# Hybrid encoder block on 8 cores: two turns by TensorE, later down weights, x on the GpSimd queue

## The chip, the cores and the metric

One Trainium2 chip, all 8 cores, the same program on each; a core computes 2 of the 16 sequences. The time of a run is the device time of the slowest core in microseconds (us); the median of several runs counts. The profile and the trace are of one execution. TensorE, VectorE, ScalarE, GpSimd and SyncE appear as PE, DVE, ACT, POOL and SP (PEld is TensorE's weight load).

## The reference, cut to what is computed

```
a = rmsnorm(h, g_mix);  z = a @ w_in                    # (B, S, 1792)
q, k, v, zu, zv = split(z)
attn_o = windowed_gqa(q, k, v, sink)                    # keys within 128 tokens, ALiBi, sinks
sgu_o = gelu(zu) * (w_s @ layernorm(gelu(zv)) + b_s)    # per chunk of 128 tokens
merged = concat(rmsnorm(attn_o, g_attn_out), rmsnorm(sgu_o, g_sgu_out))
h = h + merged @ w_out
c = rmsnorm(h, g_ffn);  gate, val = split(c @ w_up)     # 2816 columns each
h = h + (gelu(dwconv3(gate)) * val) @ w_down
h = h + (p @ w_ple_proj) * sigmoid(rmsnorm(h, g_ple) @ w_ple_gate)
out = rmsnorm(h, g_final)
```

x is (16, 2048, 1024) in fp32. Weights and the transposed copies of x and p are read in fp32 and cast to bf16 by GpSimd's DMAs.

## The kernel before

A core has 4096 tokens: 32 blocks of 128, 16 pairs of blocks, 16 windows of 256 (a window is a pair in stage 2). The list of jobs that `order()` returns is the program of every engine: each engine walks it, does its own part of each job, in this order, and waits on semaphores for the others. So what stands earlier in the list holds back, on the same engine, what stands later.

Stage 1 mixes tokens. For a pair i: KV(i) and Q(i) project xT, STATS(i) takes the sums of squares of the two x blocks (ScalarE) and makes 1/rms and small diagonal matrices of it (GpSimd), which RB(i) spreads with TensorE. For a block n: SC (scores) with the exponential on ScalarE, MASK, PV, NORM_ATT; UVZ, LN_A, LN_B, MIX, NORM_SGU. The two NORM jobs leave the block's merged rows in `mrg` (bf16; counted by `aos_done` and `sgs_done`). T(n) turns them into `mT` with a DMA transpose that SyncE issues (L1083). OUT(n) multiplies `mT` by `wout` (L557), VectorE adds x (L832), STORE_H(n) stores the sum to `hmid`.

Stage 2 is the gated MLP and the embedding. LOAD_A(n) loads h, NORM_A(n) normalises it to `cb` (ScalarE squares at L676, GpSimd scales at L912), TURN(n) turns it by DMA into `cT`. U(w, ci) makes gate (L574) and value (L578) of window w for one of 22 column chunks; VectorE and ScalarE do the convolution and the gelu (U, U_END). DN(n) multiplies by the down weights (L587), then come G, P3 and FINAL for the block. The up weights are in six groups of chunks; groups 0 to 4 are loaded and scaled during stage 1, group 5 (chunks 19 to 21) is loaded by LOAD_UP(5) at L991 when the last merged rows are done, and scaled by VectorE in eight pieces at U(0,10) to U(0,17) (L740). The down weights come in three loads (L1000): chunks 0 to 4 and 5 to 13 where the space of the stage 1 weights is free, 14 to 21 after the last OUT.

The list FIRST holds the start of stage 1 by hand, LAST the change of stages. In LAST stand, after MIX(30): NORM_SGU(30), NORM_A(3), TURN(2), TURN(3), LOAD_DN(0), LOAD_DN(1), T(30), OUT(29), MIX(31), NORM_SGU(31), LOAD_UP(5), U(0,0), OUT(30), T(31), U(0,1) to U(0,3), OUT(31), U(0,4) and on.

There are two DMA queues that matter: q0, on which GpSimd's loads run (casting ones among them), and q1, on which all of SyncE's run: the loads of x, h, the stores, the turns. At the start SyncE loads x of blocks 0 to 3, waits until the second half of wq is there, and loads x of blocks 4 to 7; GpSimd loads wkv, xT of pair 0, wq, the identity, xT of pairs 1 to 3, the z weights, the out weights. `banks_of()` deals PSUM banks to the jobs of TensorE, two at a time, four in turn.

Of the kernel before, what the change touches and what calls it, by code (L numbers as in the profile page):

```python
# [20 lines left out]
F32, BF16 = dt.float32, dt.bfloat16  # L21
# [6 lines left out]
NBLK = NTOK // 128  # L28
# [46 lines left out]
TENSOR = ("KV", "RB", "Q", "SC", "PV", "UVZ", "MIX", "OUT", "U", "DN", "G", "P3")  # L75
# [110 lines left out]
def banks_of(jobs):  # L186

    at, turn = {}, 0
    for j in jobs:
        if j[0] in ("Q", "DN", "G") and j[2] == 1:  # L190
            at[j] = at[j[0], j[1], 0]
        elif j[0] in TENSOR:
            at[j] = 2 * (turn % 4)
            turn += 1
    return at
# [15 lines left out]
def build_nc():  # L211
# [5 lines left out]
    x_d = din("x", [NTOK, D])  # L217
# [59 lines left out]
    ident = at("ident", C_OFF, [128], BF16)  # L277
# [7 lines left out]
    x_r = [after("x", [D], F32) for _ in range(8)]  # L285
# [11 lines left out]
    mT_r = [after("mT", [8, 128], BF16) for _ in range(2)]  # L297
# [58 lines left out]
    def ps(b, k=1):  # L356
        return psum[:, b:b + k, :].rearrange("p a b -> p (a b)")
# [7 lines left out]
    def mrg_of(n):  # L365
        return mrg_x[n] if n < 8 else mrg_r[n % 2]
# [12 lines left out]
    bank = banks_of(jobs)  # L379
# [15 lines left out]
    for b in range(NBLK):  # L395
        w = b // 2
        n = (1 if w % WPS == 0 else 2) if b % 2 == 0 else (1 if w % WPS == WPS - 1 else 0)
        halo[b] = halo[b - 1] + n

    with ExitStack() as st:  # L400
        def sem(name):
            return st.enter_context(nc.semaphore(name))


        x_in = [sem(f"x_in{k}") for k in range(8)]
        mT_in = [sem(f"mT_in{k}") for k in range(2)]
# [17 lines left out]
        k_made, v_made, rb_made, q_made, sc_made, pv_made, uvz_made, mix_made, out_made, gate_made, val_made, dn_made, g_made, p3_made = [  # L424
            sem(n) for n in ("k_made v_made rb_made q_made sc_made pv_made uvz_made mix_made out_made gate_made "
# [6 lines left out]
        va_ones, wkv_scaled, wq_scaled, wz_scaled, wout_scaled, up5_scaled, wg_scaled, bias_hi, bias_df, bias_lo, rb_copied, v_scaled, q_scaled, masked, den_done, rden_done, ao_done, ln_stats, ln_mv, ln_a, nn_done, sgo_done, h_added, halo_done, tap_left, tap_right, u_done, r_added, s_done, r_done, f_done = [  # L432
            sem(n) for n in ("va_ones wkv_scaled wq_scaled wz_scaled wout_scaled up5_scaled wg_scaled bias_hi bias_df bias_lo rb_copied v_scaled "
                             "q_scaled masked den_done rden_done ao_done ln_stats ln_mv ln_a nn_done sgo_done h_added halo_done "
# [3 lines left out]
            sem(n) for n in ("consts_set var_done rs_done rsh_done x_stats dg_done ln_rstd aos_done sgs_done up_scaled cb_done db_done o_rstd").split()]  # L438

# [4 lines left out]
        def c_ready(w, b):  # L444

            w.wait_ge(cT_in[b % 4], 16 * (b // 4 + 1))


        def tensor_program(pe):
            q = Passed(pe)  # L450
# [8 lines left out]
            for job in jobs:  # L459
# [77 lines left out]
                elif name == "MIX":  # L537
# [176 lines left out]
        def vector_program(dve):  # L714
            q = Passed(dve)
            for job in jobs:
# [105 lines left out]
                elif name == "MIX":  # L822
# [74 lines left out]
        def gpsimd_program(pool):  # L897
# [147 lines left out]
        def sync_program(sp):  # L1045
            q = Passed(sp)

            def load_x(n):
                if n >= 8:
                    q.wait_ge(h_stored[n % 8], 16 * (n // 8))  # L1050
                sp.dma_start(x_r[n % 8], x_d[n * 128:(n + 1) * 128, :]).then_inc(x_in[n % 8], 16)

            for job in jobs:
                name = job[0]
                if name == "SETUP":
# [17 lines left out]
                elif name == "T":  # L1073
# [132 lines left out]
```

## Time and profile before

| | us |
|---|---|
| median of 3 runs (lowest, highest) | 1581.21 (1579.33, 1585.79) |
| the profiled execution | 1582.4 |
| its span, core 2, the slowest | 1580.9 |
| spans of the other cores | 1559.6 to 1580.6 |
| TensorE busy in the span | 1460.5 (92%) |

A row of a timeline has the start in us from the span's start, the length, the engine, the line, the operation, output<-input, how many, and in brackets the idle time before it and what ended it. "q" behind an engine's name is its sequencer, which issues DMAs. A row of waits has who waited for whom, us in total, times, the longest.

### The profile page before, as it was taken

How to read it: one execution, taken by the hardware profiler on the slowest of the kernel's cores; microseconds unless marked ns; L12 is line 12 of the kernel's file. 1: busy time of each engine (PE TensorE's matmuls, PEld its weight loads, DVE VectorE, ACT ScalarE, POOL GpSimd, SP SyncE). 2: the span in 40 equal slices, each digit the busy share in tenths (PEclk: the TensorE clock that was granted, in tenths of full speed). 3: DMA queues.
4: the chain of work that ended last, by engine and by line, in shares of the span. 5: the costliest groups of instructions: out<-in, count | busy, mean ns of one | idle time of the engine just before them, and what ended most of it. 6: DMA issues, size and time to landing. Idle time of an engine off the chain costs nothing.

```text
span 1580.9 us, 32445 instructions; the slowest of 8 cores (1559.6 to 1580.9 us)
## 1 busy us (share of the span) xinstructions
PE 1460.5 (92%) x10735; PEld 974.6 (62%) x10840; DVE 892.4 (56%) x1730; ACT 709.7 (45%) x1303; POOL 428.6 (27%) x804
## 2 busy tenths in 40 slices
PE   4688999999827899999999999999999999999996
PEld 3444555555415585766857667586775857768572
DVE  2675666666624474654746556474564745647464
ACT  3655666666712252443525335263342534425242
POOL 3344777777630111111102111021010111100101
PEclk9899999999968999999999999999999999999998
DMA  9846778776386902141322303223132131411022
GB/s 185 150 92 151 162 172 170 166 172 151 117 152 132 212 12 74 45 105 26 86 61 58 104 15 97 61 58 99 20 97 61 52 88 31 104 35 51 22 57 67
DMA packets 134165, 148.98 MB, mean 94 GB/s; under 512 B 105552, under 2 KB 107760, under 8 KB 131952
## 3 DMA queue, kind: packets, MB, share of 16 engines
q1 hardware_dynamic: 125472, 110.40, 26.3%
q0 software_dynamic: 8528, 36.49, 14.4%
q8 instruction: 90, 1.47, 0.4%
q14 instruction: 75, 0.61, 0.2%
HBM read 124.62 MB, written 33.55 MB: 100 GB/s over the span
## 4 chain that ended last, share of the span: by engine, by line
PE 64%; DMA 11%; issue 8%; DVE 7%; POOL 5%; ACT 4%; SPq 1%; DVEq 0%; POOLq 0%; ACTq 0%
PE ps L587 19%; PE ps L578 15%; PE ps L574 14%; PE ps L596 7%; DMA x<-x 4%; PE ps L535 3%; DMA mT<-mrg 3%; PE ps L557 3%; DMA wq<-w_q 1%; DVE t L854 1%; DVE hR L884 1%; DVE sg L881 1%; DMA hA<-hmid 1%; DMA hmid<-x 1%; ACT sg L707 1%
## 5 line engine op out<-in xcount | busy, mean ns | idle before, releaser
L574 PE MATMUL ps<-cT,upg 128*128 128x258 bf16 x2816 | 374.2, 274 | 4.9 <-DVE upv L740 3.1
L578 PE MATMUL ps<-cT,upv 128*128 128x256 bf16 x2816 | 364.9, 272 | 4.2 <-DVE uT L869 4.0
L587 PE MATMUL ps<-dn,uT 128*128 128x512 bf16 x1376 | 304.7, 379 | 1.7
L574 PEld LDWEIGHTS ps<-cT,upg 128*128 128x128 bf16 x2816 | 275.0, 98 | 48.9 <-issue 5.5
L685 ACT ACTIVATE t<-ps,convp 128x256 f32<-128x256 f32 x352 | 196.3, 562 | 240.7 <-PE ps L574 232.3
L578 PEld LDWEIGHTS ps<-cT,upv 128*128 128x128 bf16 x2816 | 272.8, 97 | 43.9 <-issue 8.2
L903 POOL TENSOR_SCALAR ss<-ss 128x1 f32<-128x1 f32 (+1 forms) x112 | 21.6, 193 | 935.0 <-ACT sg L711 396.0
L587 PEld LDWEIGHTS ps<-dn,uT 128*128 128x128 bf16 x1408 | 137.7, 98 | 162.8
L854 DVE SCALAR_TENSOR_TENSOR t<-ps,convp,t 128x256 f32<-128x256 f32 x352 | 169.6, 482 | 107.5 <-ACT t L685 107.1
L856 DVE SCALAR_TENSOR_TENSOR t<-ps,convp,t 128x256 f32<-128x256 f32 x352 | 170.3, 484 | 38.7 <-DVE t L854 2.3
L692 ACT ACTIVATE ge<-t 128x256 bf16<-128x256 f32 x352 | 144.0, 409 | 58.1 <-DVE t L856 55.0
L707 ACT ACTIVATE sg<-ps 128x1024 f32<-128x1024 f32 x32 | 32.8, 1024 | 280.4 <-PE ps L596 280.2
L557 PE MATMUL ps<-wout,mT 128*128 128x512 bf16 x495 | 118.0, 386 | 37.6 <-DMA mT<-mrg 34.8
L869 DVE TENSOR_TENSOR uT<-ge,ps 128x256 bf16<-128x256 bf16 x352 | 144.7, 411 | 6.7 <-ACT ge L692 6.5
L875 DVE TENSOR_TENSOR hR<-ps,hR 128x1024 f32<-128x1024 f32 x32 | 39.2, 1225 | 149.4 <-PE ps L587 149.4
L535 PE MATMUL ps<-wz,xT 128*128 128x512 bf16 x485 | 114.0, 380 | 4.1 <-ACT gvu L654 1.4
L596 PE MATMUL ps<-wg,dT 128*128 128x512 bf16 x496 | 114.9, 379 | 0.8
L557 PEld LDWEIGHTS ps<-wout,mT 128*128 128x128 bf16 x512 | 49.5, 99 | 98.4 <-issue 44.4
L647 ACT ACTIVATE E<-ps,rsx 128x1024 bf16<-128x1024 f32 x92 | 99.8, 1108 | 19.2 <-PE ps L510 16.3
L881 DVE SCALAR_TENSOR_TENSOR sg<-sg,ps 128x1024 f32<-128x1024 f32 x32 | 39.1, 1221 | 105.0 <-ACT sg L707 105.0
L786 DVE TENSOR_TENSOR E<-E,expb 128x1024 bf16<-128x1024 bf16 x92 | 66.3, 731 | 44.9 <-ACT E L647 44.1
L596 PEld LDWEIGHTS ps<-wg,dT 128*128 128x128 bf16 x512 | 50.1, 98 | 60.4
(108 smaller groups left out, 1448.4 us busy)
## 6 DMA issues: line engine op xcount, KB each, us to landing
x<-x SPq DMA_DIRECT2D x32, 512.0 KB, 4.5
hmid<-x SPq DMA_DIRECT2D x32, 512.0 KB, 4.2
hA<-hmid SPq DMA_DIRECT2D x32, 512.0 KB, 4.5
hR<-hmid SPq DMA_DIRECT2D x32, 512.0 KB, 4.7
out<-hR SPq DMA_DIRECT2D x32, 512.0 KB, 2.9
xT<-xT POOLq DMA_DIRECT2D x16, 512.0 KB, 7.9
upg<-w_up POOLq DMA_DIRECT2D x4, 1024.0 KB, 11.8
upv<-w_up POOLq DMA_DIRECT2D x4, 1024.0 KB, 11.5
```

The lines of the kernel that those rows point to most:

```text
L535: mm = pe.matmul(ps(b + half), xT[:, k, ts], wz[half][:, k, :], start=k == 0, stop=k == 7)
L557: mm = pe.matmul(ps(b + half), mT_r[n % 2][:, k, :], wout[:, k, half * 512:half * 512 + 512], start=k == 0, stop=k == 7)
L574: mm = pe.matmul(ps(b)[:, 0:PW + 2], up[gi, 0][:, k, o:o + 128], cT[:, k, LH - 1:LH + PW + 1], start=k == 0, stop=k == 7)
L578: mm = pe.matmul(ps(b + 1)[:, 0:PW], up[gi, 1][:, k, o:o + 128], cT[:, k, LH:LH + PW], start=k == 0, stop=k == 7)
L587: mm = pe.matmul(ps(b), uT[:, ci, ts], dn_row(ci)[:, half * 512:half * 512 + 512], start=ci == 0, stop=ci == NFC - 1)
L596: mm = pe.matmul(ps(b), dT_of(n)[:, k, :], wg[:, k, half * 512:half * 512 + 512], start=k == 0, stop=k == 7)
L647: act.activation(E_r[(k - 1) % 4], ps(bank[job], 2), AF.Exp, scale=rsx_r[(kb // 2) % 4][:, 2 + kb % 2:3 + kb % 2]).then_inc(exp_done)
L685: act.activation(t1_r[c % 2], ps(bank[job])[:, 1:PW + 1], AF.Identity, scale=convp[:, ci, 1:2], bias=convp[:, ci, 3:4]).then_inc(tap_mid)
L692: act.activation(ge_r[c % 2], t1_r[c % 2], AF.Gelu_apprx_tanh).then_inc(ge_done)
L854: dve.scalar_tensor_tensor(t1, pg[:, 0:PW], convp[:, ci, 0:1], t1, ALU.mult, ALU.add).then_inc(tap_left)
L856: dve.scalar_tensor_tensor(t1, pg[:, 2:PW + 2], convp[:, ci, 2:3], t1, ALU.mult, ALU.add).then_inc(tap_right)
L869: dve.tensor_tensor(uT[:, ci, :], ge_r[c % 2], ps(bank["U", w, ci] + 1)[:, 0:PW], ALU.mult).then_inc(u_done)
```

## The change

The transposes of blocks 30 and 31 move from SyncE's queue to TensorE: eight 128x128 transposes against the identity into one PSUM bank, which VectorE copies into `mT`. T(30) and T(31) keep their places in the list, and with a bank of their own they shift the banks of all later jobs by one and then two turns. LOAD_DN waits on GpSimd until the `cT` of blocks 0 to 3 has landed. The loads of x of blocks 2 to 7 leave SyncE's program and follow the xT of their pair in GpSimd's; SyncE's wait for wq goes with them.

```
+BY_DMA = NBLK - 2
...
@@ tensor_program
+                elif name == "T" and job[1] >= BY_DMA:
+                    n, b = job[1], bank[job]
+                    take(b, (m_copied, n - BY_DMA + 1))
+                    q.wait_ge(ident_in, 16)
+                    q.wait_ge(aos_done, n + 1)
+                    q.wait_ge(sgs_done, n + 1)
+                    for c in range(8):
+                        mm = pe.transpose(ps(b).bitcast(BF16)[:, c * 128:(c + 1) * 128], mrg_of(n)[:, c * 128:(c + 1) * 128], ident)
+                    mm.then_inc(t_made)
                 elif name == "OUT":
                     n, b = job[1], bank[job]
-                    q.wait_ge(mT_in[n % 2], 16 * (n // 2 + 1))
+                    if n < BY_DMA:
+                        q.wait_ge(mT_in[n % 2], 16 * (n // 2 + 1))
+                    else:
+                        q.wait_ge(m_copied, n - BY_DMA + 1)
...
@@ vector_program
+                elif name == "T" and job[1] >= BY_DMA:
+                    n = job[1]
+                    q.wait_ge(t_made, n - BY_DMA + 1)
+                    q.wait_ge(out_made, n - 1)
+                    dve.tensor_copy(mT_r[n % 2], ps(bank[job]).bitcast(BF16).rearrange("p (c t) -> p c t", c=8)).then_inc(m_copied)
...
@@ gpsimd_program, SETUP
                     for i in range(1, 4):
                         load_xT(i)
+                        for n in (2 * i, 2 * i + 1):
+                            pool.dma_start(x_r[n], x_d[n * 128:(n + 1) * 128, :]).then_inc(x_early[n // 2 - 1], 16)
...
@@ gpsimd_program, LOAD_DN
                     q.wait_ge(*((out_made, NBLK) if job[1] == 2 else (uvz_made, NBLK)))
+                    for b in range(4):
+                        c_ready(q, b)
...
@@ sync_program, SETUP
-                    load_x(2)
-                    load_x(3)
-                    q.wait_ge(wq_in[1], 16)
-                    for n in range(4, 8):
-                        load_x(n)
...
-                elif name == "T":
+                elif name == "T" and job[1] < BY_DMA:
```

TensorE at the change of stages, from MIX(30) on, before (L545, L549 are MIX, L557 OUT, L574 and L578 U):

```order
L545 MATMUL ps<-nn,wsT 128x64 x8
L549 MATMUL ps<-ind,bs2x 128x512
L557 MATMUL ps<-wout,mT 128x512 x16
L545 MATMUL ps<-nn,wsT 128x64 x8
L549 MATMUL ps<-ind,bs2x 128x512
L574 MATMUL ps<-cT,upg 128x258 x8
L578 MATMUL ps<-cT,upv 128x256 x8
L557 MATMUL ps<-wout,mT 128x512 x16
L574 MATMUL ps<-cT,upg 128x258 x8
```

The same place now (MIX has L555 and L559, the transposes L567, OUT L579, U L596 and L600):

```order
L555 MATMUL ps<-nn,wsT 128x64 x8
L559 MATMUL ps<-ind,bs2x 128x512
L567 MATMUL ps<-ident,mrg 128x128 x8
L579 MATMUL ps<-wout,mT 128x512 x16
L555 MATMUL ps<-nn,wsT 128x64 x8
L559 MATMUL ps<-ind,bs2x 128x512
L596 MATMUL ps<-cT,upg 128x258 x8
L600 MATMUL ps<-cT,upv 128x256 x8
L579 MATMUL ps<-wout,mT 128x512 x16
L567 MATMUL ps<-ident,mrg 128x128 x8
L596 MATMUL ps<-cT,upg 128x258 x8
```

The turn of block 30 stands ahead of OUT(29), that of block 31 ahead of U(0,1).

GpSimd at the start, before, from xT of pair 0 to the z weights:

```order
L946 DMA xT<-xT 128x2048
L958 DMA wq<-w_q 128x2048 x2
L959 MEMSET nhalf 128x16
L960 MEMSET ones 128x128
L961 MEMSET ind 128x512
L962 MEMSET bs2x 128x128
L963 DMA ident<-ident 128x128
L946 DMA xT<-xT 128x2048 x3
L967 DMA wz<-w_zv 128x4096
```

The same place now, from the identity on:

```order
L990 DMA ident<-ident 128x128
L973 DMA xT<-xT 128x2048
L994 DMA x<-x 128x1024 x2
L973 DMA xT<-xT 128x2048
L994 DMA x<-x 128x1024 x2
L973 DMA xT<-xT 128x2048
L994 DMA x<-x 128x1024 x2
L996 DMA wz<-w_zv 128x4096
```

Six loads of x stand between those of xT, ahead of all weights that come after wq.

## Rows read from the trace of the kernel before

**Rows 1.** View of the cores: span, mean granted TensorE clock.

```profile
core 0: 1559.6 us, clock 0.978
...
core 2: 1580.9 us, clock 0.979
```

**Rows 2.** Waits of TensorE from 430 to 560 us (total, times, longest).

```profile
PE ps L557 <- DMA mT<-mrg: 34.5, 1, 34.5
PE ps L574 <- DVE upv L740: 3.1, 1, 3.1
```

**Rows 3.** Timeline of all engines, 420 to 540 us.

```profile
440.10 0.40 PE L545 MATMUL ps<-nn,wsT 128*128 128x64 bf16 x8
...
440.55 3.62 PE L557 MATMUL ps<-wout,mT 128*128 128x512 bf16 x15
...
444.30 0.69 POOL L912 TENSOR_SCALAR mrg<-sgo,sst 128x512 bf16<-128x512 f32 x1 [0.17 <-POOL sst L909]
...
446.09 1.23 DVE L832 TENSOR_TENSOR x<-ps,x 128x1024 f32<-128x1024 f32 x1
...
447.20 1.17 POOL L1000 DMA_DIRECT2D dn<-w_down  x2
...
448.76 29.71 SPq L1083 DMA_TRANSPOSE mT<-mrg  x1
...
449.97 0.69 POOL L912 TENSOR_SCALAR mrg<-sgo,sst 128x512 bf16<-128x512 f32 x1 [0.18 <-POOL sst L909]
451.31 0.60 POOL L991 DMA_DIRECT2D upg<-w_up  x1 [0.65 <-POOL mrg L912]
...
482.85 5.03 PE L557 MATMUL ps<-wout,mT 128*128 128x512 bf16 x15 [34.45 <-DMA mT<-mrg]
...
497.77 1.06 PE L574 MATMUL ps<-cT,upg 128*128 128x258 bf16 x8
```

**Rows 4.** DMA queues, 457 to 462 us: packets, MB, share of 16 engines.

```profile
q0 software_dynamic: 67, 0.91, 107.8%
q1 hardware_dynamic: 67, 0.02, 2.4%
```

**Rows 5.** Timelines of TensorE, VectorE and ScalarE, 508 to 537 us.

```profile
508.40 1.06 PE L574 MATMUL ps<-cT,upg 128*128 128x258 bf16 x8
...
511.60 0.54 DVE L740 TENSOR_SCALAR upg<-upg,gvec 128x384 bf16<-128x384 bf16 x2
...
519.40 1.06 ACT L676 ACTIVATE cb<-hA 128x1024 bf16<-128x1024 f32 x1 [3.61 <-DMA hA<-hmid]
...
528.01 0.54 DVE L740 TENSOR_SCALAR upv<-upv,gvec 128x384 bf16<-128x384 bf16 x2
...
528.81 1.06 PE L574 MATMUL ps<-cT,upg 128*128 128x258 bf16 x8 [3.08 <-DVE upv L740]
...
535.98 18.94 PE L587 MATMUL ps<-dn,uT 128*128 128x512 bf16 x86
```

**Rows 6.** Timeline of all engines, 0 to 60 us.

```profile
26.81 1.14 DVE L727 TENSOR_SCALAR wq<-wq,gvec 128x512 bf16<-128x512 bf16 x4 [4.08 <-DMA wq<-w_q]
...
27.26 1.06 ACT L618 ACTIVATE junk<-x 128x1024 bf16<-128x1024 f32 x1 [2.14 <-DMA x<-x]
...
34.60 0.38 PE L483 MATMUL ps<-dg,ones 128*128 128x256 bf16 x2
...
45.15 1.06 ACT L618 ACTIVATE junk<-x 128x1024 bf16<-128x1024 f32 x1 [6.47 <-DMA x<-x]
...
47.44 0.61 PE L510 MATMUL ps<-qT,kz 64*128 64x512 bf16 x2 [6.39 <-ACT E L647]
```

**Rows 7.** DMA issues, 440 to 560 us: KB, us to landing; cT over the span.

```profile
dn<-w_down POOLq DMA_DIRECT2D x1, 2048.0 KB, 18.4
...
upg<-w_up POOLq DMA_DIRECT2D x1, 768.0 KB, 26.0
...
cT<-cb SPq DMA_TRANSPOSE x32, 3.8
```

More of the change, by code:

```diff
@@ L74 @@
 OF_PAIRS = ("KV", "RB", "Q", "STATS", "LOAD_XT")
-TENSOR = ("KV", "RB", "Q", "SC", "PV", "UVZ", "MIX", "OUT", "U", "DN", "G", "P3")
+BY_DMA = NBLK - 2
+TENSOR = ("KV", "RB", "Q", "SC", "PV", "UVZ", "MIX", "T", "OUT", "U", "DN", "G", "P3")
 def group_of(ci):
@@ L191, in banks_of @@
             at[j] = at[j[0], j[1], 0]
-        elif j[0] in TENSOR:
+        elif j[0] in TENSOR and not (j[0] == "T" and j[1] < BY_DMA):
             at[j] = 2 * (turn % 4)
@@ L405, in build_nc @@
         x_in = [sem(f"x_in{k}") for k in range(8)]
+        x_early = [sem(f"x_early{k}") for k in range(3)]
         mT_in = [sem(f"mT_in{k}") for k in range(2)]
@@ L422, in build_nc @@
             sem(n + "_in") for n in "wg wp ident wsT ind gvec dtab sink bsf0 bsf1 lng lnb convp gfin bslo".split()]
-        k_made, v_made, rb_made, q_made, sc_made, pv_made, uvz_made, mix_made, out_made, gate_made, val_made, dn_made, g_made, p3_made = [
-            sem(n) for n in ("k_made v_made rb_made q_made sc_made pv_made uvz_made mix_made out_made gate_made "
+        k_made, v_made, rb_made, q_made, sc_made, pv_made, uvz_made, mix_made, t_made, out_made, gate_made, val_made, dn_made, g_made, p3_made = [
+            sem(n) for n in ("k_made v_made rb_made q_made sc_made pv_made uvz_made mix_made t_made out_made gate_made "
                              "val_made dn_made g_made p3_made").split()]
@@ L430, in build_nc @@
                              "tap_mid ge_done p_squared tanh_done o_squared").split()]
-        va_ones, wkv_scaled, wq_scaled, wz_scaled, wout_scaled, up5_scaled, wg_scaled, bias_hi, bias_df, bias_lo, rb_copied, v_scaled, q_scaled, masked, den_done, rden_done, ao_done, ln_stats, ln_mv, ln_a, nn_done, sgo_done, h_added, halo_done, tap_left, tap_right, u_done, r_added, s_done, r_done, f_done = [
+        va_ones, wkv_scaled, wq_scaled, wz_scaled, wout_scaled, up5_scaled, wg_scaled, bias_hi, bias_df, bias_lo, rb_copied, v_scaled, q_scaled, masked, den_done, rden_done, ao_done, ln_stats, ln_mv, ln_a, nn_done, sgo_done, m_copied, h_added, halo_done, tap_left, tap_right, u_done, r_added, s_done, r_done, f_done = [
             sem(n) for n in ("va_ones wkv_scaled wq_scaled wz_scaled wout_scaled up5_scaled wg_scaled bias_hi bias_df bias_lo rb_copied v_scaled "
-                             "q_scaled masked den_done rden_done ao_done ln_stats ln_mv ln_a nn_done sgo_done h_added halo_done "
+                             "q_scaled masked den_done rden_done ao_done ln_stats ln_mv ln_a nn_done sgo_done m_copied h_added halo_done "
                              "tap_left tap_right u_done r_added s_done r_done f_done").split()]
@@ L438, in build_nc, with x_ready @@
             sem(n) for n in ("consts_set var_done rs_done rsh_done x_stats dg_done ln_rstd aos_done sgs_done up_scaled cb_done db_done o_rstd").split()]
+        def x_ready(w, n):
+            if 2 <= n < 8:
+                w.wait_ge(x_early[n // 2 - 1], 32)
+            else:
+                w.wait_ge(x_in[n % 8], 16 * (n // 8 + (n % 8 < 2)))
         def xT_ready(w, i):
@@ L549, in tensor_program @@
                     pe.matmul(ps(b), bs2x, ind16, start=False, stop=True, skip_group_check=True).then_inc(mix_made)
+                elif name == "T" and job[1] >= BY_DMA:
[7 more added lines that the diff above has]
+                    mm.then_inc(t_made)
                 elif name == "OUT":
                     n, b = job[1], bank[job]
-                    q.wait_ge(mT_in[n % 2], 16 * (n // 2 + 1))
+                    if n < BY_DMA:
+                        q.wait_ge(mT_in[n % 2], 16 * (n // 2 + 1))
+                    else:
+                        q.wait_ge(m_copied, n - BY_DMA + 1)
                     for half in range(2):
@@ L615, in square_x @@
                     n = 2 * i + bb
-                    q.wait_ge(x_in[n % 8], 16 * (n // 8 + 1))
+                    x_ready(q, n)
                     q.wait_ge(x_squared, n)
@@ L830, in vector_program @@
                     q.wait_ge(out_made, n + 1)
-                    q.wait_ge(x_in[n % 8], 16 * (n // 8 + 1))
+                    x_ready(q, n)
                     dve.tensor_tensor(x_r[n % 8], ps(bank[job], 2), x_r[n % 8], ALU.add).then_inc(h_added)
```

## The prediction

> **What bounds the kernel now.** I read the view of the cores first [rows 1]: core 2 is the slowest with 1580.9 us, core 0 needs 1559.6 at the same granted clock, so what differs is waiting, not speed. Everything below is read on core 2. The reader should next look at who TensorE waits for between stage 1 and stage 2 [rows 2]: one wait of 34.5 us for `mT<-mrg`, the turned merged rows of block 30, and one of 3.1 us for the scaled up weights of group 5. The timeline there [rows 3] shows why. GpSimd issues two loads of down weights at 447.20; SyncE wants to turn block 30 by DMA at 448.76 and is held in that one instruction for 29.71 us; OUT(30) starts at 482.85. In that time queue q0 (GpSimd's) and q1 (SyncE's) give as many packets, 67 and 67 in 5 us, but q0's hold 0.91 MB and q1's 0.02 MB [rows 4]: the two queues take turns by packet, and a turn by DMA consists of 256 B packets (0.02 MB by 67), so it creeps until q0 is empty. After 535.98, where DN(0) starts [rows 5], lie 1580.9 - 536.0 = 1044.9 us of stage 2 that the change doesn't edit. At the start the reader should see TensorE wait 6.39 us at 47.44, because ScalarE waited 6.47 us for an x block [rows 6].
>
> **The change part by part.** *Turning block 30 on TensorE.* It now stands between MIX(30) and OUT(29) and waits for the normalised rows that GpSimd finishes at 444.30 + 0.69 = 444.99 [rows 3]. MIX(30) with its bias is over at about 440.7, so TensorE, which so far went on with OUT(29) at 440.55, is idle for 4.3 us, with OUT(29), MIX(31) and U(0,0) queued behind. Eight transposes of 128 columns: the nearest row is MIX, eight matmuls of 64 columns in 0.40 us [rows 3], so 0.4 to 0.8; I take 0.6. Then OUT(29) 3.6, MIX(31) 0.6, U(0,0) 1.8: 445.6 + 6.0 = 451.6. The copy out of PSUM has 1024 columns like the residual add at 446.09, 1.23 us [rows 3]; it lies beside OUT(29) and costs nothing. So OUT(30) starts near 452, where it started at 482.85.
>
> *Block 31.* Its turn needs GpSimd, which now waits at the down weights for the first four turns of stage 2. The fourth is issued when its rows are normalised, at 447.3; a turn lands in 3.8 us [rows 7] if q0 is silent, so the weights are issued near 451.2, and the normalisation of block 31 behind them ends near 454, against 449.97 + 0.69 before [rows 3]. TensorE comes there at 452 + 3.6 = 455.6, so that wait is hidden; if a turn took 6 us, it would cost about 1. Then a turn 0.6, U(0,1) to U(0,3) 3 x 1.77 (six units from 497.77 to 508.40 [rows 3, 5]), 0.7 for a PSUM bank that comes free late, OUT(31) 3.5: U(0,4) at 465.7. After the 34.5 us pause the first 15 matmuls took 5.03 us instead of 3.62 [rows 3]; a pause of 4.3 us should cost less than that 1.4, I add 0.6: **466.3 instead of 497.77, 31.5 us earlier**.
>
> *Group 5 of the up weights.* It is queued behind the down weights on q0, and the vector engine scales it from U(0,10) on, in order with the convolution taps, so it is now the next thing that can be late. Before: first scaling at 511.60, 13.8 behind U(0,4). After: 466.3 + 13.8 = 480.1, if it has landed. It landed 451.31 + 26.0 = 477.3, which is 30.1 behind the issue of the down weights [rows 3, 7]; 451.2 + 30.1 = 481.3, and now q1 holds stores of h (4 KB packets) instead of 256 B packets: three blocks of 128 packets and a bit over 16 DMA engines, about 26 turns each. A 4 KB packet at q0's pace takes 0.36 us [rows 4], in fp32 with half the elements 0.18: 26 x 0.18 = 4.7, less the 1 us of the turns that are gone and some overlap, gives 484. The ends are 480 and 489. From the first to the last scaling it took 528.01 - 511.60 = 16.4, of which 3.6 was ScalarE's wait for hA [rows 5]; I take 13.7: 497.7. U(0,19) follows 0.8 later, DN(0) 7.2 behind that [rows 5]: 505.7. **DN(0) moves from 536.0 to about 505.5, 30.5 us earlier.** Ends: 36 (group 5 in time) and 23 (below).
>
> *Third load of down weights, wg, hA, hR.* dn(14..21) took 18.4 us [rows 7] and now follows group 5 in one burst: 488 + 16 = 504, needed in the middle of DN(0) at 508. Cover of 4 us; if it is gone, each us costs one. The turns of blocks 4 and 5 wait behind q0's gate weights and can land as U(1,0) starts (505 + 19 [rows 5]); I allow 0 to 3 and put nothing into the sum.
>
> *x of blocks 2 to 7 on GpSimd's queue.* They leave q1, where each packet waits its turn against weights, and stand in q0 behind wq and the xT of their pair, ahead of the z and out weights. The second half of wq is in at 26.7 [rows 6]. By q0's pace (0.91 MB in 5 us [rows 4]) 512 KB of xT take 2.8 us, an x block between half of it (half the elements) and as much. So x3 lands between 32 and 35 (before: 27.2 [rows 6]) and x5 between 38 and 43.5 (before: 45.1). RB(1) needs the statistics of block 3; it stood 7.3 behind the start of that square [rows 6], the upper end of that chain; I take 5, so RB(1) at 37 instead of 34.60, 2.4 late. Without its wait ScalarE's next exponential would have come 6.5 earlier than 46.2; 39.7 + 2.4 = 42.1. **4 us earlier**, ends 0 and 6. GpSimd issues six more DMAs (some 0.6 us each, as its pair at 447.20 took 1.17 [rows 3]), 3.5 us before its first statistics, which then waited long for the identity: nothing. The z weights come no later than before, since six x blocks left the queue that took turns with them.
>
> Sum: 30.5 + 4 = 34.5. The profiled execution took 1582.4 (span 1580.9 and 1.5 around it), 1.2 above the median 1581.2 of the runs shown. 1582.4 - 34.5 - 1.2 = **1547**, 1541 if group 5 is in time.
>
> The Trainium skill, "TensorE: Matmul & The Clock Gate", Part 4: PE-mode transpose, gives about 275 ns for a 128x128 bf16 transpose inside a kernel. By that eight take 2.2 us, an estimate, and the sum would be 3 us smaller: 1550; no row before shows such a transpose.
>
> **The rivals.**
> *x gains nothing.* All transfers share the same DMA engines, so what x gains another operand loses: x3 at 35 puts RB(1) at 40, and x5 at 43.5 leaves 1.5. For: the DMA engines are full until the first weights are in. Against: what is wanted first now stands first. Time: 1547 + 4 = 1551. The Trainium skill, "DMA: Bandwidth & Descriptors", section Issuing engines are not separate DMA queues, says this: another issuing engine saves no more than issue time. The trace agrees that they share, but by packets, 67 to 67 [rows 4].
> *hA starves in q1.* Stores of blocks 30 and 31 stand ahead of hA(4) in q1; each block has 128 rows, as each weight load has, so each needs a whole weight load's turns. If hA(4) gets in with the last down weights, at 495 to 504, ScalarE stops at U(0,14) (488) for 7 to 16 us instead of 3.6 [rows 5]. Time: 1554 to 1562, say 1556. Against: by that count hA(4) is through with group 5, at 487.
> *Group 5 is in time:* no wait, 1541.
> *The turn by DMA was not the cause:* OUT(30) waits for something else of the same queue, only the start gains: 1577. Against it speaks that OUT(30) needs nothing else that is late [rows 2].
> *Slower.* Both bursts of weights, stores of h and loads of hA and hR are now one burst that no pause divides, on eight cores at once. Should q0 fall to half its pace, group 5, which each us it is later than 480 holds the vector engine one us, decides; from a landing at about 515 on, the 31 us are eaten. At 530 DN(0) starts near 551: 1581 + 15 - 4 = 1592. Against: nothing in [rows 4] shows q0 near half its pace.
>
> **How the numbers follow.** Forecast 0.55, group 5 in time 0.10, hA starves 0.15, x gains nothing 0.12, not the cause 0.04, slower 0.04. Predicted 1547. The range takes in the rivals down to the ends of the unknown prices: 1541 - 3 and 1556 + 4, 1538 to 1560. Faster by over 0.5% (8 us, about what can be told from no change here): 0.55 + 0.10 + 0.15 + 0.12 = 0.92; within: 0.04; slower: 0.04.
>
> **What would show it.** The wait of 34.5 us of OUT(30) gone and a wait of about 4 before the transposes of block 30; eight transposes in 0.4 to 2.2 us; the down weights issued 4 us behind the last normalisation; the scaling of group 5 starting on the landing of its weights, near 34 us behind the down weights; 1045 us from DN(0) to the end; at the start ScalarE without a wait of 6 us for x, but RB(1) some 2 us later. Wrong would be the argument if DN(0) came later than 512, if TensorE had a new wait of over 8 us, or if the time behind DN(0) changed.

## The result and the profile after

| | before | after |
|---|---|---|
| median of all 8 runs of each in the comparison | 1586.36 us | 1576.68 us |
| the profiled execution, its span (core 2, the slowest in both) | 1582.4, 1580.9 | 1568.6, 1567.1 |
| ratio to before | 1 | 0.9896, 95% interval 0.9861 to 0.9931 |
| spans of the cores, mean | 1571.9 | 1555.0 |

The forecast was 1547, 34.5 us less. The ratio gives some 16.5 us: faster, as forecast, but by less than half, and outside the range of 1538 to 1560 (1581.2 x 0.9896 = 1564.8). (In some executions of either kernel a pair of cores or more runs at a lower clock, which spoils the time: the medians of all runs contain such executions, every ratio and every other median here leaves them out, and run 7's means leave such cores out.)

Core 2 alone lost 13.8 us, the mean of the cores 16.9. So I compare by three pieces, each read off every core's timeline and averaged over the eight: the start of UVZ(0), the stretch from MIX(30) to DN(0), and what lies behind DN(0).

| mean of 8 cores, us | UVZ(0) at | MIX(30) to DN(0) | DN(0) to the end |
|---|---|---|---|
| before | 69.2 | 92.3 | 1045.0 |
| after | 69.9 | 74.6 | 1045.1 |
| forecast for after (the row before, less the gains forecast on core 2) | 65 | 62 | 1045 |

Between UVZ(0) and MIX(30) the mean is 365.4 before and 365.5 after (core 2: 370.2 and 376.0, which is where its own 13.8 differs from the mean). The start gave nothing, the change of stages 17.7 in place of 30.5.

The view of the cores after, against [rows 1]:

```profile
core 0: 1545.3 us, clock 0.985
...
core 2: 1567.1 us, clock 0.981
```

The waits on core 2 from 440 to 560 us, against [rows 2] (who waited for whom, us in total, times, longest):

```profile
ACT cb L698 <- DMA hA<-hmid: 11.3, 2, 8.5
...
PE ps L600 <- DVE uT L896: 9.2, 3, 5.3
...
DVE upg L762 <- DMA upg<-w_up: 6.0, 1, 6.0
PE ps L567 <- POOL mrg L939: 5.8, 1, 5.8
```

The 34.5 us wait for `mT` is gone. In its place stand a wait for the normalised rows (5.8), and behind it the vector engine waiting for group 5 (6.0) and ScalarE for `hA` (11.3), which reach TensorE as 9.2 us of waits for `uT`.

The timeline of core 2 after, 440 to 480 us, against [rows 3]:

```profile
446.48 0.40 PE L555 MATMUL ps<-nn,wsT 128*128 128x64 bf16 x8
...
452.93 1.01 PE L567 MATMUL ps<-ident,mrg 128*128 128x128 bf16 x8 [5.83 <-POOL mrg L939]
...
453.73 5.99 PE L579 MATMUL ps<-wout,mT 128*128 128x512 bf16 x16
...
454.05 0.69 DVE L854 COPY mT<-ps 128x1024 bf16<-128x1024 bf16 x1 [1.23 <-PE ps L567]
...
458.69 1.17 POOL L1031 DMA_DIRECT2D dn<-w_down  x2 [3.65 <-DMA cT<-cb]
...
461.20 15.90 SPq L1116 DMA_DIRECT2D hmid<-x  x3
...
465.23 0.61 PE L567 MATMUL ps<-ident,mrg 128*128 128x128 bf16 x8
...
475.14 1.06 PE L596 MATMUL ps<-cT,upg 128*128 128x258 bf16 x8
```

Two things to see: OUT(29) at 453.73 took 5.99 us for what took 3.62 before, and the store of block 29 goes out at 461.20, 2.5 us *behind* the down weights. The clock in that place (columns: stretch, its length, busy time and instructions of PE, PEld, DVE, ACT and POOL, granted clock, DMA share, GB/s):

```profile
453.00:460.00 7.00, 7.00 (x33) 3.28 (x33) 0.80 (x2) 0.00 (x0) 2.89 (x5) 0.61 0.20 37
460.00:475.00 15.00, 14.46 (x105) 9.72 (x104) 8.39 (x15) 3.78 (x9) 2.58 (x5) 1.00 0.99 172
493.00:497.00 4.00, 0.91 (x9) 0.55 (x6) 1.70 (x6) 0.12 (x1) 0.00 (x0) 0.88 1.02 199
497.00:503.00 6.00, 5.80 (x28) 4.12 (x29) 3.84 (x13) 1.27 (x3) 0.00 (x0) 0.51 1.07 214
```

Behind the waits of 5.83 and 3.29 the clock is granted at 0.61 and 0.51, mostly the 1.2 GHz level; from 460 on it is back at 1.00. So each of these waits of TensorE cost its own length and then some 2 to 3 us more (5.99 - 3.62 = 2.4 at OUT(29); behind each of the two later waits three U matmul groups of 1.86 to 1.93 in place of 1.03 to 1.06, some 2.6).

The timeline of core 2, 474 to 545 us, against [rows 5]:

```profile
495.19 0.55 DVE L762 TENSOR_SCALAR upg<-upg,gvec 128x384 bf16<-128x384 bf16 x2 [5.99 <-DMA upg<-w_up]
...
497.20 1.87 PE L600 MATMUL ps<-cT,upv 128*128 128x256 bf16 x8 [3.29 <-DVE uT L896]
...
507.51 1.06 ACT L698 ACTIVATE cb<-hA 128x1024 bf16<-128x1024 f32 x1 [8.45 <-DMA hA<-hmid]
...
510.76 1.86 PE L600 MATMUL ps<-cT,upv 128*128 128x256 bf16 x8 [5.35 <-DVE uT L896]
...
516.12 0.54 DVE L762 TENSOR_SCALAR upv<-upv,gvec 128x384 bf16<-128x384 bf16 x2
...
522.22 19.16 PE L609 MATMUL ps<-dn,uT 128*128 128x512 bf16 x88
```

The start of core 2, 0 to 62 us, against [rows 6]:

```profile
35.25 1.06 ACT L640 ACTIVATE junk<-x 128x1024 bf16<-128x1024 f32 x1 [16.93 <-DMA x<-x]
...
36.49 1.06 ACT L640 ACTIVATE junk<-x 128x1024 bf16<-128x1024 f32 x1
...
41.74 0.58 PE L493 MATMUL ps<-dg,ones 128*128 128x256 bf16 x2 [6.98 <-POOL dg L967]
...
45.08 1.06 ACT L640 ACTIVATE junk<-x 128x1024 bf16<-128x1024 f32 x1
...
48.41 3.12 ACT L669 ACTIVATE E<-ps,rsx 128x1024 bf16<-128x1024 f32 x3 [0.94 <-PE ps L520]
```

ScalarE no longer waits for x4 and x5 (45.08, no bracket), but it waited until 35.25, and RB(1) stands at 41.74 behind a wait of 6.98 where it stood at 34.60. One wait took the other's place. The squares at 35.25 and 36.49 are those of x2 and x3. x2 had landed at 32.42, but the two loads of a pair now count on one semaphore (`x_early`, waited for at 32), so the square of x2 too waited for x3, which landed at 35.11.

### The profile page after: what moved, and what is told of

It reads as the page before. It is cut to its first block, busy times and chain, and to the rows that moved or that the text cites. A ratio compares the mean times of both kernels' runs of the same rounds, so it can differ in the third digit from the quotient of the medians.

```text
span 1567.1 us, 32580 instructions; the slowest of 8 cores (1543.1 to 1567.1 us)
## 1 busy us (share of the span) xinstructions
PE 1475.0 (94%) x10856; PEld 978.2 (62%) x10856; DVE 893.3 (57%) x1732; ACT 709.5 (45%) x1303; POOL 431.6 (28%) x810
## 4 chain that ended last, share of the span: by engine, by line
PE 71%; DVE 7%; issue 7%; DMA 7%; ACT 4%; POOL 3%; DVEq 0%; SPq 0%; ACTq 0%; POOLq 0%
PE ps L609 19%; PE ps L600 15%; PE ps L596 14%; PE ps L618 7%; PE ps L545 5%; PE ps L579 4%; DMA x<-x 4%; DMA hA<-hmid 2%; PE ps L505 2%; DVE t L881 1%; DVE hR L911 1%; DVE sg L908 1%; PE ps L534 1%; ACT sg L729 1%; PE ps L520 1%
## 5 line engine op out<-in xcount | busy, mean ns | idle before, releaser
L600 PE MATMUL ps<-cT,upv 128*128 128x256 bf16 x2816 | 367.5, 274 | 12.1 <-DVE uT L896 12.1
L596 PE MATMUL ps<-cT,upg 128*128 128x258 bf16 x2816 | 375.4, 275 | 0.9 <-DVE upv L762 0.9
L609 PE MATMUL ps<-dn,uT 128*128 128x512 bf16 x1408 | 309.0, 379 | 0.0
L600 PEld LDWEIGHTS ps<-cT,upv 128*128 128x128 bf16 x2816 | 273.9, 98 | 53.0 <-issue 16.4
L596 PEld LDWEIGHTS ps<-cT,upg 128*128 128x128 bf16 x2816 | 275.8, 98 | 45.3 <-issue 1.3
L545 PE MATMUL ps<-wz,xT 128*128 128x512 bf16 x512 | 118.6, 386 | 2.5 <-ACT gvu L676 1.4
L579 PE MATMUL ps<-wout,mT 128*128 128x512 bf16 x512 | 118.9, 385 | 0.5 <-DVE wout L757 0.4
L808 DVE TENSOR_TENSOR E<-E,expb 128x1024 bf16<-128x1024 bf16 x92 | 65.1, 720 | 44.4 <-ACT E L669 43.6
L545 PEld LDWEIGHTS ps<-wz,xT 128*128 128x128 bf16 x512 | 49.6, 99 | 63.7 <-issue 11.6
L579 PEld LDWEIGHTS ps<-wout,mT 128*128 128x128 bf16 x512 | 49.7, 99 | 61.8 <-issue 7.6
```

Of the source, the lines that this page charges most:

```text
L545: mm = pe.matmul(ps(b + half), xT[:, k, ts], wz[half][:, k, :], start=k == 0, stop=k == 7)
L579: mm = pe.matmul(ps(b + half), mT_r[n % 2][:, k, :], wout[:, k, half * 512:half * 512 + 512], start=k == 0, stop=k == 7)
L596: mm = pe.matmul(ps(b)[:, 0:PW + 2], up[gi, 0][:, k, o:o + 128], cT[:, k, LH - 1:LH + PW + 1], start=k == 0, stop=k == 7)
L600: mm = pe.matmul(ps(b + 1)[:, 0:PW], up[gi, 1][:, k, o:o + 128], cT[:, k, LH:LH + PW], start=k == 0, stop=k == 7)
L609: mm = pe.matmul(ps(b), uT[:, ci, ts], dn_row(ci)[:, half * 512:half * 512 + 512], start=ci == 0, stop=ci == NFC - 1)
```

## The experiments

All figures in us. The three pieces are means over the eight cores of the profiled execution; the ratio is to runs of the kernel before on the same chip, with its 95% interval.

| run | UVZ(0) at | MIX(30) to DN(0) | behind DN(0) | ratio |
|---|---|---|---|---|
| 1 x back on SyncE | 69.5 | 72.2 | 1044.8 | none, see below |
| 2 turns alone | 69.2 | 86.1 | 1044.6 | 0.9920 (0.9886 to 0.9954) |
| 3 wait alone | 69.5 | 89.1 | 1045.0 | 0.9959 (0.9924 to 0.9994) |
| 4 x alone | 68.9 | 93.7 | 1045.1 | 0.9981 (0.9945 to 1.0016) |
| 5 hA early | 70.1 | 67.1 | 1047.8 | 0.9891 (0.9844 to 0.9938) |
| 6 dn(5..13) late | 70.2 | 79.5 | 1045.0 | 0.9922 (0.9895 to 0.9950) |
| 7 turn of block 30 late | 70.2 | 66.0 | 1049.2 | 0.9870 (0.9821 to 0.9918) |
| 8 the three together | 70.0 | 57.3 | 1057.2 | 0.9846 (0.9795 to 0.9897) |
| 9 five edits | 69.9 | 63.1 | 1045.8 | 0.9843 (0.9790 to 0.9896) |
| 10 five, x back | 69.5 | 61.8 | 1046.2 | 0.9793 (0.9749 to 0.9837) |
| 11 five, x split | 67.7 | 65.1 | 1046.1 | 0.9854 (0.9825 to 0.9884) |
| 12 turns of blocks 2, 3 on TensorE | 68.6 | 60.1 | 1046.8 | 0.9813 (0.9775 to 0.9851) |

Row 7 is the mean of cores 2 to 7. For kernel 1 two runs are left, too few for a ratio: 1561.55 and 1565.47, against five of the changed kernel from 1563.29 to 1573.11. Against the changed kernel (0.9861 to 0.9931) only the intervals of 10 and 12 lie wholly below: what 5 to 9 and 11 do is read from the pieces of one execution each, and the times don't tell them from the changed kernel.

### Which part of the change gives the gain

Runs 1 to 4 take the change apart.

**1, x of blocks 2 to 7 back on SyncE's queue:**

```
                     for i in range(1, 4):
                         load_xT(i)
-                        for n in (2 * i, 2 * i + 1):
-                            pool.dma_start(x_r[n], ...)
...
+                    load_x(2)
+                    load_x(3)
+                    q.wait_ge(wq_in[1], 16)
+                    for n in range(4, 8):
+                        load_x(n)
```

> The changed kernel with x of blocks 2 to 7 back on SyncE's queue; the turns on TensorE and the wait of the down weights stay. Theory A (read from the two traces: the wait for x3 only took the place of the wait for x5, so the move of x is worth nothing): within 4 us of the changed kernel, 1561 to 1569; RB(1) near 34.6 again, a wait for x5 of 6 us back. Theory B (the prediction: the move is worth 4 us): 1569. Theory C (the later z weights and the later first statistics cost something): 1558 to 1561.

**2, the turns on TensorE alone** (1, and LOAD_DN without its wait for `cT`):

> The kernel before with the turns of blocks 30 and 31 on TensorE alone: no wait of the down weights, x as before. Theory A (OUT(30) waited for nothing of queue q1 but its own turn; what is left in q1 are turns of window 1, which are wanted only at 541): the 34.5 us wait is gone just as in the changed kernel, the up weights of group 5 come some 4 us earlier since the down weights aren't held, but the turn of block 3 creeps in front of the stores and of hA, so hA(4) still comes at 500 or later: 1560 to 1570, as the changed kernel. Theory B (the wait is needed, as the turn of block 3 holds all of q1 behind it): hA(4) lands 10 us or more later than in the changed kernel, 1575 or more.

**3, the wait alone** (1, and `BY_DMA = NBLK`):

> The kernel before with the wait of the down weights alone: turns of all blocks by DMA, x as before. Theory A (a turn by DMA that isn't out before the burst creeps through it; block 30's is issued behind block 3's, near 456, the down weights 2 to 3 us later, so more than a third of its 256 B packets are caught): OUT(30) starts at 480 to 492, no gain, 1578 to 1590. Theory B (the wait alone lets the turn of block 30 out, and the turn on TensorE adds nothing to it): OUT(30) before 462, 1560 to 1570.

**4, x alone** (`BY_DMA = NBLK`, LOAD_DN without its wait):

> The kernel before with x of blocks 2 to 7 on GpSimd's queue alone. Theory A (nothing gained: the wait for x3 takes the place of that for x5): 1579 to 1584, the wait of 34.5 us unchanged; RB(1) near 41.7 and the wait of 6.4 us at 47 gone. Theory B (the prediction): 1577. The start of UVZ(0) tells it with less noise than the time: 70 by A, 66 by B (69.9 before on core 2).

The move of x is worth nothing: 4 gives 0.9981 with 1 inside the interval and UVZ(0) at 68.9 against 69.2, and taking it out again (1) loses nothing that can be seen. On core 2 RB(1) went to 38.07 behind a new wait of 5.33 in 4, and back to 33.25, with the wait of 6.6 for x5, in 1. Theory A held in both, though in 4 RB(1) came earlier than its 41.7.

In 2 my theory A fell, and not for the reason that B named. 1560 to 1570 was expected, the runs had a median of 1576.6 (B's 1575 or more), 86.1 from MIX(30) to DN(0). The timeline of its slowest core, 7:

```profile
449.31 1.17 POOL L1023 DMA_DIRECT2D dn<-w_down  x2
449.44 1.22 SPq L1131 DMA_TRANSPOSE cT<-cb  x1
...
460.39 1.06 PE L592 MATMUL ps<-cT,upg 128*128 128x258 bf16 x8
...
484.40 0.42 DVE L892 TENSOR_TENSOR uT<-ge,ps 128x256 bf16<-128x256 bf16 x1 [22.88 <-DMA cT<-cb]
...
484.97 0.37 PE L596 MATMUL ps<-cT,upv 128*128 128x256 bf16 x1 [23.52 <-DVE uT L892]
```

I had written that the turns left in q1 are wanted only for window 1. But `uT` lies over the `cb` of blocks 2 and 3, so the vector engine may write no column of it until these two are turned (U_END waits for them in window 0). The turn of block 3 was issued 0.13 us behind the first down weights and took the wait of 34.5 over, as one of 23.5. So this is what the wait in LOAD_DN buys.

In 3 both theories fell in part: the time was A's (a median of 1582.4), the early OUT(30) was B's. The turn of block 30, issued at 453.18, was out before the burst; that of block 31 crept, and it was OUT(31) that waited (core 6, timeline from 449 to 500):

```profile
456.56 6.24 PE L575 MATMUL ps<-wout,mT 128*128 128x512 bf16 x15 [4.82 <-DMA mT<-mrg]
464.79 9.68 SPq L1108 DMA_TRANSPOSE mT<-mrg  x1
492.15 5.33 PE L575 MATMUL ps<-wout,mT 128*128 128x512 bf16 x15 [24.04 <-DMA mT<-mrg]
```

Together: of the 92.3 the turns alone save 6.2, the wait alone 3.2, both 20.1 (run 1). There are three turns by DMA near the burst, and whichever is left in it costs 23 to 34 us. This confirms the cause that the prediction named, a turn by DMA that creeps beside weights, and shows that it takes both parts to be rid of it. That it creeps by packets fits the kernel before in more than the one window of [rows 4]: from 452 to 477, in five windows of 5 us, q0 and q1 gave 80 and 80, 67 and 67, 44 and 43, 51 and 51, 177 and 177 packets. No run changed the size of the packets alone.

### Where the missing 13 us of the change of stages went

**5, hA ahead of the burst:**

```
-... ("OUT", 31), ("STORE_H", 31), ("LOAD_A", 4), ("LOAD_A", 5), ("U", 0, 4),
+... ("OUT", 31), ("STORE_H", 31), ("U", 0, 4),
-... ("TURN", 2), ("TURN", 3), ("LOAD_DN", 0),
+... ("TURN", 2), ("TURN", 3), ("LOAD_A", 4), ("LOAD_A", 5), ("LOAD_DN", 0),
```

> The changed kernel with the loads of hA(4) and hA(5) issued right behind the turn of block 3, ahead of the burst, in place of behind the store of block 31. Theory A (hA starves in q1, where the stores of three blocks stand ahead of it; that is most of what the second half of the window 0 loses): hA(4) lands before 472 in the time of core 2 of the changed kernel, ScalarE's waits of 8.45 and 2.89 us go, group 5 still lands near 495; from MIX(30) to DN(0) 66 to 68 in the mean of the cores in place of 74.6, the time 7 to 9 us below the changed kernel. Theory B (the vector engine's wait for group 5 and the down weights set the end anyway): 73 to 75, no change.

**6, down weights 5 to 13 behind group 5:** ("LOAD_DN", 1) moves behind ("LOAD_UP", 5, 1).

> The changed kernel with the load of down weights 5 to 13 moved behind that of group 5 in q0. Theory A (group 5 comes 10 us or more earlier and the wait of 5.99 us for it goes, but hA(4) still lands near 507, as q0 gives as many packets ahead of it as before, so ScalarE waits 14 us in place of 8.45): 72 to 74.6 from MIX(30) to DN(0), 0 to 3 us gained. Theory B (group 5 is what holds the end): 68 to 69, 6 us gained.

**7, the turn of block 30 behind OUT(29):** ("T", 30) and ("OUT", 29) change places.

> The changed kernel with the turn of block 30 behind OUT(29) in place of ahead of it. Theory A: TensorE's wait of 5.8 us and the half clock behind it (2 to 2.4 us in OUT(29)) go, U(0,4) comes 8 us earlier; the store of block 29 is out before the burst and hA(4) lands some 10 us earlier, near 497; group 5 lands near 494 as before, so the vector engine waits longer for it: 68 to 72 from MIX(30) to DN(0), 3 to 6 us gained. Theory B (the burst alone sets DN(0)): 74 to 75, nothing gained. Theory C (all 8 us stay): 66.

**8, the three together.**

> The changed kernel with the three edits together: hA(4) and hA(5) ahead of the burst, down weights 5 to 13 behind group 5, the turn of block 30 behind OUT(29). Theory A (these three waits are what the prediction missed behind MIX(30)): no wait of over 2 us for hA or group 5; U(0,4) 20 behind MIX(30), DN(0) 34 to 38 behind that with a wait of 0 to 5 us for the third load of down weights: 55 to 59 from MIX(30) to DN(0) in place of 74.6, the time 15 to 19 us below the changed kernel, 1546 to 1552. Theory B (the bytes of the burst bound it, some 47 us of packet time from the first down weights on): DN(0)'s second half of chunks waits to 512 in the time of core 2, 62 to 66, 1554 to 1558.

5 did what A said up to DN(0): 67.1, ScalarE's waits for `hA` gone (no such row), group 5's wait 6.8. The time did not follow, 0.9891 where 7 to 9 us had been expected: 2.7 of the 7.5 went again behind DN(0) (1047.8; on core 2 U(1,0) waited 2.8 for the turns of blocks 4 and 5), and the rest doesn't show in the ratio. 6 is the miss. A allowed 0 to 3 us of gain, it lost 5 (79.5). The waits of its core 2, 430 to 560 us:

```profile
ACT cb L698 <- DMA hA<-hmid: 20.8, 1, 20.8
PE ps L600 <- DVE uT L896: 18.6, 2, 18.0
```

and of its timeline, 480 to 512 us:

```profile
495.94 1.06 ACT L698 ACTIVATE cb<-hA 128x1024 bf16<-128x1024 f32 x1 [20.83 <-DMA hA<-hmid]
...
510.81 1.46 PE L609 MATMUL ps<-dn,uT 128*128 128x512 bf16 x6
```

Group 5 was there in time, and ScalarE came to `hA(4)` so much earlier: one wait of 20.8, which stopped TensorE for 18.0 in one piece. That alone need cost nothing. But `hA(4)` itself came later: in the mean of the cores it landed 64.5 behind MIX(30) in place of 59.6, and this 4.9 is the whole loss, for DN(0) stands 15.0 behind that landing in both kernels (14.8 to 15.2 on each of the eight cores). The likely reason: the store of block 31 and `hA(4)`, issued at 458.72 and 459.09, now go mostly beside down weights with packets of 16 to 18 KB (of q0's packets from 460 to 480, 146 have that size and 32 have 6 KB), where in the changed kernel group 5 with its 6 KB packets stood beside the stores (233 of 6 KB and 63 of 18 KB from 478 to 497), and the queues alternate by packet. So group 5 alone was no bound; `hA` was.

7 gained 8.6 up to DN(0) (66.0), all of what theory C gave, where I had expected the burst to eat half; 4.1 of it went again behind DN(0) (1049.2). It did not come as A had it: U(0,4) was 3.4 us earlier on core 2 and not 8, since TensorE still waited 5.1 us for the merged rows, in two pieces. On core 2 the store of block 29 had landed (450.1) when the burst had just begun (449.0), `hA(4)` landed 38.0 behind the first down weights in place of 48.7, and ScalarE's wait for it was 1.6:

```profile
PE ps L567 <- POOL mrg L939: 5.1, 2, 2.6
ACT cb L698 <- DMA hA<-hmid: 1.6, 1, 1.6
```

8 reached 57.3, as A expected, 4.5 us more than the prediction asked of the change (61.8), and then gave 12 us back behind DN(0), as B said; the median of its four runs was 1558.4, B's end. By the two pieces together it is no better than 5 or 7 alone: 1114.5, 1114.9 and 1115.2, against 1119.7 of the changed kernel. Core 2's waits:

```profile
DVE cT L874 <- DMA cT<-cb: 31.0, 2, 28.1
PE ps L609 <- DMA dn<-w_down: 10.4, 1, 10.4
PE ps L567 <- POOL mrg L939: 2.5, 2, 1.5
```

With TensorE hardly waiting up to DN(0), the third load of down weights is late. Its issues, 445 to 510 us (KB, us to landing):

```profile
dn<-w_down POOLq DMA_DIRECT2D x1, 2048.0 KB, 45.5
```

It took 18.4 before [rows 7] and 38.9 in the changed kernel. From 445 to 510 the packets of q0 and q1 took 76.6% and 23.3% of the 16 engines' time, so nothing was left free: now the bytes of the burst are the bound.

### A version that beats both

**9, five edits:** the three, and ("LOAD_DN", 0) behind ("LN_A", 31) without a wait for `cT` (group 5 waits for it in its place), and LOAD_GFIN in window 1.

> The kernel of the three edits with two more: down weights 0 to 4 are loaded behind the last UVZ without a wait for the turns (group 5 and the rest of the down weights wait for them), and the norm vector gfin is loaded in window 1. Theory A (what the three edits left is the 10.4 us wait for the third load of down weights; its landing is the sum of the packets ahead of it, 7.2 us of them the first load's and 1.4 gfin's): it lands 8 to 9 us earlier against DN(0), the wait is 0 to 3 us, behind DN(0) 1045 to 1049 in the mean of the cores in place of 1057, 55 to 59 ahead of it as before; the time 8 us below the three edits, near 1551. Theory B (the turns of blocks 2 and 3 now creep through the first load and U_END(0,0) waits for them): a wait of over 4 us before U(0,1), no gain.

**10, the same with x as in 1.**

> The same with x of blocks 2 to 7 back on SyncE's queue as in the kernel before. Theory A (the move of x is worth nothing): within 3 us of the kernel with five edits, RB(1) near 34.6, UVZ(0) at 69 to 70 in the mean of the cores (70.0 with x on GpSimd's queue). Theory B (the prediction): 4 us more.

**11, the same with x of blocks 2 and 3 on SyncE, of 4 to 7 on GpSimd.**

> The same with x of blocks 2 and 3 on SyncE's queue early, as in the kernel before, and x of blocks 4 to 7 on GpSimd's queue as in the changed one. Theory A (the wait for x3 took the place of that for x5, so without both the start is shorter): RB(1) at 35 to 37, ScalarE without a wait of over 2 us for x5, UVZ(0) at 65 to 67 in the mean of the cores in place of 70.0, 3 to 4 us below the kernel with five edits. Theory B (the bytes of the start bound it, and the z weights, not x, set UVZ(0)): UVZ(0) at 69 to 70 again.

**12, as 10, the turns of blocks 2 and 3 on TensorE too:**

```
+                elif name == "TURN" and job[1] in ON_PE:
+                    n, b = job[1], bank[job]
+                    take(b, (c_copied, n - 1))
...
+                    for c in range(8):
+                        mm = pe.transpose(ps(b).bitcast(BF16)[:, c * 128:(c + 1) * 128], cb_of(n)[:, ...], ident)
```

> The kernel with five edits and x on SyncE's queue, but the turns of blocks 2 and 3 of stage 2 on TensorE too (behind the turns of blocks 30 and 31), so that no turn by DMA is left near the burst and no load waits for one. Theory A (the 256 B packets are all that made the burst wait; with them gone the first load can start at the last UVZ and delays nobody): no wait of TensorE over 2 us between MIX(30) and U(0,1) where the kernel with five edits had 3 to 7 us for the halo of block 2; 56 to 59 from MIX(30) to DN(0) in the mean of the cores in place of 61.8, behind DN(0) 1045 to 1047; 1102 to 1105 together in place of 1108, the time 3 to 5 us below it. Theory B (what is gained ahead is lost to the landing of the third load of down weights, the bytes bound it): 1108 together, the same time.

9: the wait for the third load is gone (1045.8 behind DN(0)), as A said, but B holds too: the turns of blocks 2 and 3 now meet the first load, U(0,0), which needs a column of block 2, stands 12.9 behind MIX(30) in the mean of the cores in place of 6.9, and MIX(30) to DN(0) grows from 57.3 to 63.1. Net 5.6 better than 8 by the two pieces, 1108.9 against 1114.5; the 8 us in the time are not to be seen (0.9843 against 0.9846). 10 against 9 says again that the move of x is worth nothing or less. 11: with x2 and x3 early and x4 to x7 on GpSimd the start is 2 us shorter (67.7), between the theories, though its cores, from 64.8 to 70.8, overlap those of 9 (66.1 to 72.4); one core of it stood still for another reason (last section). 12 lies between its theories: 1106.9 for the two pieces, 1.1 less than 10, where A wanted 1102 to 1105 and B 1108. U(0,0) came to 8.9 behind MIX(30) (11.7 in 10), but U(0,1) has a new wait for `uT` of 2.31 on core 2, since TensorE and the vector engine now do the turn of block 3 ahead of it. The ratios of 10 and 12 overlap.

Kernel 10 is faster than the kernel before and the changed one: 0.9793, with an interval wholly below that of the changed kernel (0.9861 to 0.9931); its runs had a median of 1551.1.

## Why the prediction was right in direction and wrong in size

**Right.** What bounded the kernel: the wait of 34.5 for the creeping turn is gone, and runs 2 and 3 show that a turn left in the burst brings it back. Behind DN(0) nothing changed: 1045.0 and 1045.1, 1044.9 on core 2 in both. Block 31's turn had no wait. The down weights came out when the fourth turn had landed, 12.2 behind MIX(30) (the prediction: 11.1). The copy out of PSUM took 0.69 (1.23 taken) beside OUT(29). The wait for x5 went.

**The transposes.** 1.01 us for eight while the clock was low, 0.61 at full clock; the prediction took 0.6. Durations of one, in ns (least, median, most), on core 2:

```profile
L567 PE MATMUL ps<-ident,mrg x16: 219/243/315, 452.9 to 465.6; 128*128 128x128 bf16 x16
```

They overlap: in a row they start 56 ns apart at full clock and 106 at the low one, so eight are far shorter than eight times one. The Trainium skill ("TensorE: Matmul & The Clock Gate", Part 4: PE-mode transpose) gives about 275 ns for one inside a kernel; the trace agrees for one, at 219 to 315. The estimate of 2.2 took that figure eight times, and so was too long.

**Failed step 1: "4 us earlier" at the start.** It came to nothing (69.9 against 69.2), which is the rival *x gains nothing*. x3 "between 32 and 35" was put into the sum at 32, its early end ("RB(1) at 37", 5 behind it); it landed at 35.1. And the sum had only the square of x3 behind that landing; by the pair's semaphore that of x2 came first (35.25), so the square of x3 started at 36.49. From there to RB(1) it took 5.25, where "I take 5" was right. 3.1 + 1.4 + 0.2 = 4.7: RB(1) was 7.1 late and not 2.4. Nor did the z weights come "no later than before": on core 2 they landed at 54.9 and 60.9, before at 47.4 and 54.5. Runs 1, 4 and 10 show the zero; whether a semaphore for each block would have left some of the 4 us was not tried. The Trainium skill ("DMA: Bandwidth & Descriptors", section Issuing engines are not separate DMA queues) says that issuing DMAs from several engines saves only the time of issuing; the runs agree, 0.9981 in run 4.

**Failed step 2: "by that count hA(4) is through with group 5, at 487".** It landed at 507.4, 60.9 behind MIX(30) where the forecast had 46.9 (487 less 440.1). The count had the stores of blocks 30 and 31 ahead of `hA`; but the turn of block 30 that now stands ahead of OUT(29) pushed OUT(29), and so the store of block 29, into the burst as well. From the first scaling to the last it took 20.9 and not 13.7: 7.2 us, the largest part of the miss. The rival *hA starves in q1* (0.15) was what happened. Its condition, `hA(4)` "at 495 to 504", was met: 60.9 behind MIX(30) is 501.0 in the forecast's time. Its price, 1554 to 1562, and the 4 us that the start didn't give make 1558 to 1566, and the ratio gives 1564.8. That this landing alone sets DN(0) is seen on all cores: DN(0) stands 14.8 to 15.2 behind it (14.8 to 16.7 in the kernel before, where the prediction took most of its wait of 3.6 as gone). Run 5 shows it: with `hA` ahead, 7.5 us come back up to DN(0).

**Mis-sized step 3: the turn's wait and the pause.** "4.3", measured 5.83, and "should cost less than that 1.4, I add 0.6": OUT(29) took 5.99 for 3.62. U(0,4) stood 28.7 behind MIX(30), not 26.2. Run 7 gives 8.6 back up to DN(0), mostly by what it does to the store (below).

**Mis-sized step 4: group 5.** "gives 484", 43.9 behind MIX(30); measured 48.7 (495.19 - 446.48). Of the 4.8, 1.1 is the later issue and 3.6 the longer way: 36.4 behind the down weights (495.10 - 458.69) and not 32.8. This was covered by `hA`'s lateness and cost nothing by itself: in run 6 group 5 landed 16 us earlier in the mean, and DN(0) still stood 15.0 behind `hA(4)`.

**Terms put at nothing.** The third load of down weights landed 68.4 behind MIX(30) on core 2; the forecast had 63.9 (504) and wanted it at 67.9 (508). Its "cover of 4 us" was gone, which only the late DN(0) hid: in run 8, where DN(0) stands 56.2 behind MIX(30), it cost 10.4. The turns of blocks 4 and 5, allowed 0 to 3, cost 2.8 in run 5.

The sum on core 2 as the prediction set it up: steps 3 and 4 bring the first scaling 4.8 late, step 2 adds 7.2, and from the last scaling to DN(0) it took 6.1 and not 8.0. 4.8 + 7.2 - 1.9 = 10.1: DN(0) came 75.7 behind MIX(30) in place of 65.4, the difference of 0.2 being rounding. On the mean of the cores 92.3 - 30.5 = 61.8 was forecast and 74.6 came.

That 30.5 was there to be had, but not from this change: run 12 has 1106.9 for the two pieces against 1137.3 before, 30.4 less, with six more edits on top of the turns and the wait: they put the transfers of the burst in the order in which they are wanted, and take the last two turns out of it.

Whether the earlier store of block 29 or the shorter pause is the greater part of run 7's gain, the landing of `hA(4)` tells in part: on core 2 it came 10.7 earlier behind MIX(30) (50.2 and 60.9), 3.3 of it by its earlier issue and 7.3 by a shorter way, 22.9 in place of 30.2. Open: how much of the shorter way is the store's doing alone; no run moved the store without the turn.

## What to carry to other kernels

When a long wait is taken away, list every transfer that its pause had let through, and for each the instruction that now issues it and whether that comes before or behind the burst: here a transposition put ahead of one matmul group moved a store into the burst, and a load behind it starved. Before you speed up one of two late operands, look which of them the end follows at a fixed distance (here `hA(4)`, 15.0 us on every core). And a load moved within one queue changes what the other queue's packets wait beside: in run 6 it brought group 5 in time and `hA(4)` 4.9 us later. A change in two parts may gain little in either alone (6.2 and 3.2 us) and 20 in both.

## What the runs showed that was not expected

One core in run 11 (its 65.1 in the table is 62.6 without this core) lost 24.75 us between MIX(30) and U(0,0). Its first load of down weights, 1280 KB, took 29.8 us to land where the same load took 10.5 on core 2 of the same execution (issued at 424.56, landed at 435.08), and the turns of blocks 2 and 3 landed with it (timeline of core 1, 439 to 472 us, then its issues):

```profile
440.45 0.63 POOL L1035 DMA_DIRECT2D dn<-w_down  x1
...
470.75 1.67 PE L598 MATMUL ps<-cT,upg 128*128 128x258 bf16 x7 [24.75 <-DVE cT L876]
```

```profile
dn<-w_down POOLq DMA_DIRECT2D x1, 1280.0 KB, 29.8
...
cT<-cb SPq DMA_TRANSPOSE x2, 27.0
```

Why it stood still the runs don't tell. Since the slowest of eight cores counts, such a core takes the gain of the other seven: this execution's other cores had 1528.1 to 1546.4, and its time was 1566.8. Whether such cores are also why the other kernels' means fell more clearly than their times, the runs don't tell.
